# Triangular inverses of a chunked recurrence kept as 32x32 diagonal blocks instead of 64x64

### What is the reference?

```python
def wkv7_scan(s0, r, w, k, v, kk, a):
    def step(S, inp):
        r_t, w_t, k_t, v_t, kk_t, a_t = inp
        sa = jnp.einsum('nhij,nhj->nhi', S, -kk_t)
        S = S * w_t[:, :, None, :] + sa[..., None] * (kk_t * a_t)[:, :, None, :] + v_t[..., None] * k_t[:, :, None, :]
        return S, jnp.einsum('nhij,nhj->nhi', S, r_t)
    ...
    s_fin, out = lax.scan(step, s0, xs)
```

### What was edited?

U and T are no longer kept as 64x64 for each head but as their two 32x32 diagonal blocks: 32 columns are stored, those of the first block on the first 32 partitions of a head, those of the second on the other 32. At levels 0 to 4 each head's product becomes two products of 32x32, so that the four blocks on the array's diagonal take turns. At level 5 a product goes from rows of one 32-block to columns of the other. ScalarE's and VectorE's operations of the levels work on half the columns, Y has half the size, and Uf is put together by two GpSimd operations that multiply by a 0/1 column each and, for the last 32 columns of the first 32 rows of a head, by VectorE's copies after level 5. The diff, cut to its core:

```diff
@@ -1692,7 +1692,7 @@
                         start = {"ident2": sb(c2, "ident2", [128, 64]),
                                  "restart": sb(c2, "restart", [128, KC, CH + 1]),
                                  "E": sb(c2, "E", [128, 2, KC, CH + 1]),
-                                 "Y": sb(c2, "Y", [128, 5, 2, 4, CH]),
+                                 "Y": sb(c2, "Y", [128, 5, 2, 4, CH // 2]),
                                  "S": sb(c2, "S1", [128, KC, CH])}
                         start.update((n, sem("w_" + n)) for n in ("ls_ready", "ep_done", "em_done", "s_ready", "y_zero"))
                         rates(R, K, L, A, N_, twa, wa2, inv, kk_root, start)
@@ -2059,10 +2059,14 @@
                 Uf = spare[:, 4096:4608].rearrange("p (n t) -> p n t", n=KC)
 
 
-                TUP = 512 + 32
+                TUP = 256 + 32
                 TU = spare[:, 4608:4608 + 2 * TUP].rearrange("p (h c) -> p h c", h=2)
-                Tm = lambda hf: TU[:, hf, 0:256].rearrange("p (n t) -> p n t", n=4)
-                Um = lambda hf: TU[:, hf, 256:512].rearrange("p (n t) -> p n t", n=4)
+                Tm = lambda hf: TU[:, hf, 0:128].rearrange("p (n t) -> p n t", n=4)
+                Um = lambda hf: TU[:, hf, 128:256].rearrange("p (n t) -> p n t", n=4)
+                ident32 = sb(ctx, "ident32", [128, 32])
+                in_block = sb(ctx, "in_block", [128, 2])
+                blocks_known = sem("w_blocks_known")
+                ident_ready = sem("w_ident_ready")
                 X = rstd[:, 0:512].rearrange("p (n t) -> p n t", n=KC)
                 SA = sb(ctx, "SA", [128, KC, CH])
                 names = ("til_ready g_done g_ready tm_done tm_ready y_done y_ready tu_done "
@@ -2077,6 +2081,8 @@
                 state["stores"] += 16
                 LEV = 5
                 half_rows = [(p, slice(64 * p, 64 * p + 64)) for p in range(2)]
+                quarter = lambda p, b: slice(64 * p + 32 * b, 64 * p + 32 * b + 32)
+                quarter_rows = [(b, quarter(p, b)) for p in range(2) for b in range(2)]
 
                 blocks = lambda x, lv, odd: x.rearrange("p (m two w) -> p m two w", two=2, w=1 << lv)[:, :, odd, :]
                 compact = lambda x, lv: x.rearrange("p (m w) -> p m w", w=1 << lv)
@@ -2127,11 +2133,19 @@
                             for hf in range(2):
                                 if c or lv:
                                     pe.wait_ge(tu_ready, tu_no(c, lv, hf) - 2)
+                                else:
+                                    pe.wait_ge(ident_ready, 1)
                                 for n in range(4):
-                                    for p, r in half_rows:
-                                        t = blocks(Tm(hf)[r, n, :] if lv else ident2[r, :], lv, 0)
-                                        mm = pe.matmul(compact(P[r, hf, n * 32:n * 32 + 32], lv),
-                                                       XL[r, (c * (LEV + 1) + lv) % 2, 4 * hf + n, :], t,
+                                    x = lambda r, b: XL[r, (c * (LEV + 1) + lv) % 2, 4 * hf + n, 32 * b:32 * b + 32]
+                                    if lv == LEV:
+                                        for p in range(2):
+                                            mm = pe.matmul(P[quarter(p, 1), hf, n * 32:n * 32 + 32],
+                                                           x(quarter(p, 0), 1), Tm(hf)[quarter(p, 0), n, :],
+                                                           start=True, stop=True)
+                                        continue
+                                    for b, r in quarter_rows:
+                                        t = blocks(Tm(hf)[r, n, :] if lv else ident32[r, :], lv, 0)
+                                        mm = pe.matmul(compact(P[r, hf, n * 16:n * 16 + 16], lv), x(r, b), t,
                                                        start=True, stop=True)
                                 mm.then_inc(y_done, 1)
 
@@ -2139,15 +2153,22 @@
 
                             for hf in range(2):
                                 pe.wait_ge(y_ready, y_no(c, lv, hf))
+                                if lv == LEV:
+                                    for n in range(4):
+                                        for p in range(2):
+                                            r = quarter(p, 1)
+                                            mm = pe.matmul(P[quarter(p, 0), hf, 256 + 32 * n:288 + 32 * n],
+                                                           Y[r, lv - 1, hf, n, :], Um(hf)[r, n, :],
+                                                           start=True, stop=True)
+                                    mm.then_inc(tu_done, 1)
+                                    continue
                                 for which in range(2):
-                                    if which == 0 and lv == LEV:
-                                        continue
                                     for n in range(4):
-                                        for p, r in half_rows:
+                                        for b, r in quarter_rows:
                                             u, y = Um(hf)[r, n, :], Y[r, lv - 1, hf, n, :]
                                             w, x = (u, blocks(y, lv, 0)) if which == 0 else (y, blocks(u, lv, 1))
-                                            at = 128 + 128 * which + 32 * n
-                                            mm = pe.matmul(compact(P[r, hf, at:at + 32], lv), w, x,
+                                            at = 128 + 64 * which + 16 * n
+                                            mm = pe.matmul(compact(P[r, hf, at:at + 16], lv), w, x,
                                                            start=True, stop=True)
                                 mm.then_inc(tu_done, 1)
 
@@ -2168,7 +2189,7 @@
 
                         def sa_part(c):
                             pe.wait_ge(tu_ready, tu_no(c, LEV, 1))
-                            pe.wait_ge(uf_ready, c + 1)
+                            pe.wait_ge(uf_ready, 2 * c + 2)
                             pe.wait_ge(x_ready, c + 1)
                             for n in range(KC):
                                 for p, r in half_rows:
@@ -2261,8 +2282,10 @@
                         def y_copy(c, lv):
                             for hf in range(2):
                                 act.wait_ge(y_done, tu_no(c, lv, hf))
-                                act.activation(blocks(Y[:, lv - 1, hf, :, :].rearrange("p n t -> p (n t)"), lv, 0),
-                                               compact(P[:, hf, 0:128], lv), ACT.Copy).then_inc(y_ready, 1)
+                                y = Y[:, lv - 1, hf, :, :].rearrange("p n t -> p (n t)")
+                                dst, src = (y, P[:, hf, 0:128]) if lv == LEV \
+                                    else (blocks(y, lv, 0), compact(P[:, hf, 0:64], lv))
+                                act.activation(dst, src, ACT.Copy).then_inc(y_ready, 1)
 
                         def xc(c):
                             act.wait_ge(x_done, c + 1)
@@ -2295,6 +2318,11 @@
                     @block.gpsimd
                     def _(pool):
                         pool.wait_ge(stage_in, landed)
+                        pool.tensor_copy(in_block[:, 0:1], level[:, LEV, 32:33]).then_inc(blocks_known, 1)
+                        pool.wait_ge(blocks_known, 1)
+                        pool.tensor_scalar(in_block[:, 1:2], in_block[:, 0:1], -1.0, 1.0, ALU.mult, ALU.add)\
+                            .then_inc(blocks_known, 1)
+                        pool.wait_ge(blocks_known, 2)
                         for c in range(NCH):
                             pool.wait_ge(g_ready, 4 * c + 2)
                             for lv in range(LEV + 1):
@@ -2308,9 +2336,10 @@
                             pool.wait_ge(tu_ready, tu_no(c, LEV - 1, 1))
                             if c:
                                 pool.wait_ge(sa_done, c)
-                            pool.tensor_copy(Uf[:, :, 0:32].rearrange("p (h n) t -> p h n t", h=2),
-                                             TU[:, :, 256:512].rearrange("p h (n t) -> p h n t", n=4)[:, :, :, 0:32])\
-                                .then_inc(uf_ready, 1)
+                            for b in range(2):
+                                pool.tensor_scalar(Uf[:, :, 32 * b:32 * b + 32].rearrange("p (h n) t -> p h n t", h=2),
+                                                   TU[:, :, 128:256].rearrange("p h (n t) -> p h n t", n=4),
+                                                   in_block[:, b:b + 1], None, ALU.mult).then_inc(uf_ready, 1)
 
                     @block.vector
                     def _(dve):
@@ -2347,20 +2376,21 @@
                             e = c * (LEV + 1)
                             dve.wait_ge(xl_ready, e + 1)
                             if c:
-                                dve.wait_ge(uf_ready, c)
+                                dve.wait_ge(uf_ready, 2 * c)
```

(32 more changed lines are left out.)

### What does the profiler show before the change?

How to read it: one execution, slowest core, us unless ns; L and a number is a source line. 1 busy time by engine, 2 the same in 40 slices (tenths; PEclk the granted TensorE clock), 3 DMA queues, 4 the chain that set the end, 5 groups by cost and what they waited for, 6 DMA issues and landing times. The chain is left out here.

```text
span 2094.2 us, 50218 instructions
## 1 busy us (share of the span) xinstructions
PE 1906.3 (91%) x22747; PEld 1759.7 (84%) x22747; DVE 853.3 (41%) x1177; ACT 650.1 (31%) x1028; POOL 705.5 (34%) x314
## 2 busy tenths in 40 slices
PE   5998696999999999998899989996756999999998
PEld 5995574668999999997799889996235999999998
DVE  2003256773531033244531356562987532033242
ACT  3212243765331133232234322221013332133231
POOL 2320001663434434333043323331822333434332
PEclk9996897999999999999899879998878999999999
DMA  7201982143254222222121000001011222232210
GB/s 207 88 1 41 355 291 63 52 133 142 83 210 161 82 95 87 101 81 73 42 81 61 8 8 4 4 4 74 35 51 41 91 102 101 81 101 82 101 61 42
DMA packets 54430, 184.35 MB, mean 88 GB/s; under 512 B 17286, under 2 KB 28450, under 8 KB 40010
## 3 DMA queue, kind: packets, MB, share of 16 engines
q1 hardware_dynamic: 54218, 181.14, 25.5%
HBM read 173.26 MB, written 16.25 MB: 90 GB/s over the span
## 5 line engine op out<-in xcount | busy, mean ns | idle before, releaser
L324 POOL TENSOR_TENSOR ws_t<-ring,ws_t 128x2048 fp32r<-128x2048 f32 x80 | 368.1, 4602 | 595.6 <-ACT ws_t L297 595.6
L253 PE MATMUL P<-hidh,ws_t 128*128 128x260 f32 x2688 | 435.9, 284 | 10.3 <-DVE hidl L337 10.3
L253 PE MATMUL P<-uh,ws_t 128*128 128x260 f32 x2560 | 416.8, 284 | 6.5 <-DVE ul L393 6.5
L253 PEld LDWEIGHTS P<-hidh,ws_t 128*128 128x128 f32 x2688 | 371.6, 189 | 11.1 <-issue 11.1
L253 PEld LDWEIGHTS P<-uh,ws_t 128*128 128x128 f32 x2560 | 353.7, 189 | 7.8 <-DVE ul L393 7.3
L253 PE MATMUL P<-hidl,ws_t 128*128 128x260 f32 x1344 | 271.3, 284 | 0.0
L253 PE MATMUL P<-ul,ws_t 128*128 128x260 f32 x1280 | 258.1, 283 | 0.0
L297 ACT ACTIVATE ws_t<-ring 128x2048 fp32r<-128x2048 f32 x80 | 152.8, 1910 | 286.4 <-PE P L253 286.4
L253 PEld LDWEIGHTS P<-hidl,ws_t 128*128 128x128 f32 x1344 | 207.7, 189 | 0.0
L253 PEld LDWEIGHTS P<-ul,ws_t 128*128 128x128 f32 x1280 | 197.5, 189 | 0.0
L552 DVE TENSOR_TENSOR h<-h,P 128x520 f32<-128x520 f32 x48 | 33.4, 696 | 337.1 <-PE P L253 337.1
(11 more groups left out here) (353 smaller groups left out, 2957.7 us busy)
## 6 DMA issues: line engine op xcount, KB each, us to landing
ring<-in_weights SPq DMA_DIRECT2D x104, 1024.0 KB, 4.9
ring<-in_rows SPq DMA_DIRECT2D x32, 384.0 KB, 4.4
raw<-in_rows SPq DMA_DIRECT2D x32, 384.0 KB, 4.6
ring<-in_cv_slc SPq DMA_DIRECT2D x64, 128.0 KB, 2.1
full<-in_win_k SPq DMA_DIRECT2D x8, 512.0 KB, 3.9
ring<-in_win_v SPq DMA_DIRECT2D x8, 512.0 KB, 4.3
out_win_k<-in_win_k SPq DMA_DIRECT2D x8, 512.0 KB, 5.9
out_win_v<-in_win_v SPq DMA_DIRECT2D x8, 512.0 KB, 6.6
```

Source lines behind the costliest of these rows:

```text
L253: mm = pe.matmul(P[:, n // 2 % 2 * 4 + 2 * m + hf, 0:HT], w, xs[:, i * nk + k, hf * HT:(hf + 1) * HT], start=first_k and w is wh and xs is xh,
L324: pool.tensor_tensor(ws[:, u % 2, 1, :], ring[:, u % RING, :], ws[:, u % 2, 0, :].bitcast(F32), ALU.subtract).then_inc(wsplit_ready, 1)
```

### What were the times without the change?

| | before |
|---|---|
| median of 3 runs | 2093.33 us (2091.33 to 2094.65) |
| profiled execution | 2095.93 us, span 2094.2 us |
| PE busy | 1906.3 us (91%), 22747 records |
| PEld busy | 1759.7 us (84%), 22747 records |
| DVE busy | 853.3 us (41%) |
| ACT busy | 650.1 us (31%) |
| POOL busy | 705.5 us (34%) |
| the chunk stage | from about 1221 to 1443 us of the span |

### Faster or slower?

Change in run time: +4.0%.

| | median | ratio to the kernel before, 95% interval |
|---|---|---|
| kernel before | 2093.3 us | |
| changed kernel | 2176.93 us (2171.9 to 2179.9) | 1.0398 [1.0377, 1.0419] |

These are lines of the page of the changed kernel: span, busy time and records of each engine, the clock granted to TensorE in 40 slices, and the queue that carries instructions.

A forecast was written before the change was run, and what follows sets the result against it. The prediction took TensorE's record pace in the chunk stage as the bound and summed 2093 + 0 (products) + 18 (shape changes) + 8 (records running out) to about 2118 us, range 2090 to 2140.

The forecast's parts named there:

- TensorE sets the pace, the rest lies off the path: Chunk stage: TensorE busy 28.27 of 28.4 us per chunk; smaller VectorE and ScalarE operations and the GpSimd copy do not count.
- A small product costs its turn, 15.1 ns, so that doubling the count eats the doubled parallelism: Levels 0 to 4: 832 records at 15.1 ns take 12.6 us a chunk, against 12.7 us for 416; net 0.
- Records that come this densely run out; an estimate of 1 us per chunk: Chunk stage: with 416 more records a chunk, TensorE stands waiting for issue, 1 us per chunk, 8 us in all.
- Every change of shape costs 0.1 us, 18 us in all: Chunk stage: about 22 switches between 32x32 and 64x64 products per chunk cost 2.2 us, 18 us over eight chunks.
- The rival way out: Levels 0 to 4: 832 records at 12 ns take 10.0 us, shape changes free, kernel about 2072 us; chance of faster 0.17.

### Why the prediction had the direction and missed the size

**The main cause of the 83.6 us is the supply of TensorE's instructions.** The change splits products in two, and so raises TensorE's records from 22747 to 26075. In the chunk stage the engine got on average at best one record (a weight load and a product) per 29 to 30 ns, however short the records were: their instructions came in blocks of 16 KB, one in some 3.75 us, and the engine stood idle for 32.35 of 180 us, nearly all of which ended with nothing to wait for that the profile shows. The changed kernel with half of its small products left out, back at 22747 records, took 2088.25 us, as the kernel before within 0.4%; with a quarter left out it took 2133.32 us. The kernel before with 208 one-column products added in each chunk, which brings it to 26075 records, took 2218.98 us. That is 122 us more than without them, and 46 us more than the 2173 us that the supply alone would give; how much of these 46 us is the lower clock and how much the added work is open.

**"TensorE sets the pace, the rest lies off the path": right about the place.** All of the loss is in the chunk stage, and VectorE, ScalarE and GpSimd did not become the limit. But that the engine was busy for 28.27 of 28.4 us did not show how near a second limit was: it took 31 ns a record where the supply allows 29 to 30.

**"A small product costs its turn, 15.1 ns, so that doubling the count eats the doubled parallelism": wrong.** The 15.1 ns came from products on four column groups that had three weight columns but streamed 64 columns. The records of the 32x32 products, with 16 streamed columns, followed each other at 8.75 ns. At that pace the products of levels 0 to 4 need 832 x 8.75 ns = 7.3 us of a chunk at full clock instead of 12.7: 5.4 us less, 43 us over eight chunks. The change's aim was met, and none of it reached the end of the kernel.

**"Records that come this densely run out; an estimate of 1 us per chunk": the term of the sum that was mis-sized, and it decides.** Right in kind, and seven times too small: TensorE stood idle for 32.35 of 180 us in the middle of the stage, 6.9 us of a chunk's 38.5 where the prediction had 1. It took one stop of 1.19 us from an earlier stage and guessed how often it would come. It could have been worked out instead: in that stage some 200 records had run at 15 ns and then waited, so that the supply is slower than 15 ns a record; the kernel before ran without stops at 31 ns; and a chunk of 1312 records would have needed 21.5 ns or less each to be no longer than 28.2 us. Three numbers, and the open one was the average, not the stop.

**The clock was not foreseen.** After some of the stops the records fall to half speed; the mean granted clock of the stage fell from 1.00 to 0.81, and 64x64 records after a stop took 53 ns instead of 29. It is not the main cause: with half of the small products left out the clock was 0.98 and the engine still made one record in 30 ns. Putting the next quarter back cost 45.1 us with the clock falling to 0.82, and the last quarter 43.6 us with the clock all but unchanged at 0.81. How much of the 83.6 us the low clock adds was not separated: added long products raised it to 0.91 and the changed kernel took 2215.4 us, but they were work of their own.

**"Every change of shape costs 0.1 us, 18 us in all": the way into 32x32 costs twice that, but it did not show.** In the kernel before, 16 score records took 0.82 us from their start to the next product, which has their own shape. In the changed kernel they take 1.02 us to the first 32x32 record, with 0.17 us of idle time for issue. The changed kernel's rows:

```profile
1309.44 0.85 PEld L2116 LDWEIGHTS P<-AR,BK 64*64 64x64 f32 x16
1310.46 0.34 PEld L2171 LDWEIGHTS P<-Y,ring 32*32 32x32 f32 x32 [0.17 <-issue]
```

The Trainium skill, in TensorEngine Tiling (Array Packing), section "Key Properties", says that a change of tiling mode drains TensorE; this trace agrees, with 0.2 us on the way into 32x32. On the way back it is about 0.1 us (64 small records took 0.66 us to the next 64x64 one, where 8.75 ns each would be 0.56). But with half of the small products left out every change of shape was still there and the kernel was as fast as before the change. So the drains seem to lie in time in which instructions arrive anyway. Of the 26 us of loss that were forecast, these 18 pointed the right way by luck; the direction rests on the 8 us for records that run out.

**The rival way out, small products at 12 ns and a kernel at 2072 us,** had the better price for the products (8.75 ns were measured) and would have needed a supply of instructions to match.

### What carries over to other kernels?

Before splitting TensorE's products into smaller ones, divide the stretch's time by its records: where that is already close to the 29 to 30 ns per f32 record that this kernel's instructions arrive at, fewer nanoseconds per product buy nothing and more products cost their full share. Look for idle time that ends for "issue" after dense runs anywhere in the trace, and take the average over a long dense stretch as the price, not the single stop. The same small blocks pay only if the number of instructions does not grow with them.

### What did the runs show that was not expected?

- Four 32x32 blocks on the array's diagonal, all writing one bank of PSUM, follow each other at 8.75 ns a record; two 64x64 quarters need 29 to 31 ns with 32 or 64 streamed columns.
- An engine that is busy for 99.6% of a stretch (179.25 of 180 us) and one that is busy for 83% (149.93 of 180 us) made almost the same number of records, 5763 and 5917: busy time did not tell how near the first was to a second limit.
- The instruction queue moves no more than 4 to 5 GB/s while TensorE waits for it, in bursts of 16 KB at 41 GB/s that mostly come 3.2 to 4.0 us apart, so the wait is not for bandwidth. In the middle of the stage every stop of over 0.8 us ended 2.2 to 2.7 us after the start of a burst, and the next burst started 1.1 to 1.7 us after that, as if only one block were fetched at a time. What spaces the blocks was not tried.
